# A gather ring of six slots where it had eight, and four output-weight units that stay on chip

### What does this kernel compute?

```python
merged = (jax.nn.sigmoid(ga) * (ya @ p['w_br_a']) + jax.nn.sigmoid(gb) * (yb @ p['w_br_b'])
          + jax.nn.sigmoid(gc) * (yc @ p['w_br_c']))
x = x + merged @ p['w_out']
x = x + _peer(_rmsnorm(x, p['norm2_g']), p['peer_wq'], p['peer_k1'], p['peer_k2'], p['peer_u'], p['peer_v'])
# in _peer, per block of tokens xb:
    ...
    act = jax.nn.gelu(jnp.einsum('td,thkd->thk', xb, u[experts]).astype(jnp.float32), approximate=False)
    return jnp.einsum('thk,thkd->td', (gates * act).astype(xb.dtype), v[experts])
```

### Which lines change?

The ring has six slots. The 4096 words per partition that this frees hold the first four of the eight units of `w_out` (4 x 1024 words). They are loaded once, during pass 0, by one 2 MB transfer with a semaphore of its own; pass 0 itself still takes its units from the six buffers. In the passes 1 to 3 the output projection reads units 0 to 3 there, and only units 4 to 7 pass through the double buffer. Which slots VectorE adds is still chosen by the slot's number modulo 8, so the share of the engines is as it was. The plan of slots over the points is unchanged.

```diff
-RING = 8
+RING = 6
+KEPT_UNITS = 4
...
         arena = sb("arena", [P, NT * ZW + 2048 + RING * 2 * D])
+        kept_o = sb("kept_o", [P, KEPT_UNITS, HALF * OC])
...
+            after_merge = NZ + 3 * KC
+            if after_merge <= i < after_merge + KEPT_UNITS:
+                return s["w_kept"], 16, kept_o[:, i - after_merge, :]
-            n = p * UNITS + i - (FIRST - EARLY)
+            n = p * (UNITS - KEPT_UNITS) + i + KEPT_UNITS - (FIRST - EARLY) - (KEPT_UNITS if i >= after_merge else 0)
             return w_in[n % 2], 16 * (FIRST // DEEP + n // 2 + 1), place(n % 2)
...
+            def load_kept():
+
+                sp.dma_start(kept_o[:, :, :], w_o[0:KEPT_UNITS].rearrange("k p n -> p k n")).then_inc(s["w_kept"], 16)
...
-                    first_weights({2: load_tables, 12: load_bias})
+                    first_weights({2: load_tables, 12: load_bias, NZ + 2 * EARLY: load_kept})
...
-                    weights(w_o, (HALF, OC), NO, s["o_mm"], NO * tiles_before(p), tiles)
+                    weights(w_o[KEPT_UNITS:NO], (HALF, OC), NO - KEPT_UNITS, s["o_mm"], NO * tiles_before(p) + KEPT_UNITS * tiles, tiles)
```

More of the change, by code:

```diff
@@ L111 @@
 PLAN = share_out()
-ON_VECTOR = {"z": (3, 7), (LAST, "z"): (1, 3, 5, 7), "b": (1, 5), "m": (1, 4, 6), (LAST, "m"): (1, 3, 5, 7), "o": tuple(range(RING)), "f": (2,)}
+ON_VECTOR = {"z": (3, 7), (LAST, "z"): (1, 3, 5, 7), "b": (1, 5), "m": (1, 4, 6), (LAST, "m"): (1, 3, 5, 7), "o": tuple(range(8)), "f": (2,)}
 KEPT_ROWS = list(range(0, TILES, NT))
@@ L124, in vector_slots @@
             for n in range(first, last):
-                if n % RING in ON_VECTOR.get((p, key[0]), ON_VECTOR.get(key[0], ())) and PK <= n % P < P - 1:
+                if n % 8 in ON_VECTOR.get((p, key[0]), ON_VECTOR.get(key[0], ())) and PK <= n % P < P - 1:
                     own.add(n)
@@ L208, in sb @@
             return ctx.enter_context(nc.sbuf_tensor(name, shape, dt))
-        names = STEPS + list(PRIMED) + OTHERS + [f"{name}{i}" for i in range(RING) for name in ("got", "free")]
+        names = STEPS + list(PRIMED) + OTHERS + ["w_kept"] + [f"{name}{i}" for i in range(RING) for name in ("got", "free")]
         s = {n: ctx.enter_context(nc.semaphore(n)) for n in names}
```

### Where does the old version spend its time?

One profiled execution on the slowest core, in us unless ns is written; L12 is line 12 of the kernel. 1 busy time (PEld: TensorE's weight loads), 2 busy tenths in 40 slices (PEclk: granted clock), 3 DMA queues, 4 the chain that ended last, 5 costly groups with the idle time before them and its releaser, 6 DMA issues.

```text
span 3481.3 us, 31357 instructions
## 1 busy us (share of the span) xinstructions
PE 3039.8 (87%) x9822; PEld 1756.1 (50%) x9822; DVE 2342.6 (67%) x5336; ACT 1073.2 (31%) x3251; POOL 1203.8 (35%) x1041
## 2 busy tenths in 40 slices
PE   8998989889969889889978989988998797777777
PEld 4787545446656544446655634443665463322222
DVE  1423888865576688875676879886667688854444
ACT  1211433442212424442213423443221333332222
POOL 0000433333343334343443433442334334444433
PEclk9999999999999999999998999997999899999999
DMA  6244999999999899999999999998999999999998
GB/s 232 82 155 164 412 410 416 374 366 416 420 412 402 324 421 421 392 365 407 420 419 399 405 381 399 401 385 289 404 420 419 390 378 416 412 422 421 421 421 351
DMA packets 202214, 1302.74 MB, mean 374 GB/s; under 512 B 23200, under 2 KB 27368, under 8 KB 69783
## 3 DMA queue, kind: packets, MB, share of 16 engines
q0 software_dynamic: 148704, 1083.47, 76.5%
q1 hardware_dynamic: 49431, 205.73, 15.2%
q10 hardware_dynamic: 3912, 11.54, 0.8%
HBM read 1286.43 MB, written 15.51 MB: 374 GB/s over the span
## 4 chain that ended last, share of the span: by engine, by line
PE 54%; DMA 26%; DVE 11%; ACT 4%; issue 3%; POOL 1%; DVEq 0%; ACTq 0%; SPq 0%; POOLq 0%
PE ps L938 23%; DMA arena<-uv,eidx 22%; PE ps L981 10%; PE ps L1194 5%; PE ps L1156 5%; DVE arena L1601 4%; PE ps L1160 3%; PE ps L1177 2%; DMA wbuf<-w_merge 2%; DMA wbuf<-w_o 1%; DVE xx L1556 1%; ACT wgt L1281 1%; PE ps L999 1%; ACT dgs L1288 1%; POOL arena L2099 1%
## 5 line engine op out<-in xcount | busy, mean ns | idle before, releaser
L2099 POOL DMA_INDIRECT arena<-uv,eidx x1032 | 1201.6, 1164 | 2147.2 <-PE ps L938 1598.3
L938 PE MATMUL ps<-arena,dgs 128*128 128x512 f32 x3196 | 1533.0, 622 | 276.8 <-ACT dgs L1288 263.9
L1601 DVE CUSTOM_DVE_ANT_0 arena<-arena,xx 128x1024 f32<-128x1024 f32 x1024 | 1239.8, 1222 | 610.1 <-DMA arena<-uv,eidx 598.4
L938 PEld LDWEIGHTS ps<-arena,dgs 128*128 128x128 f32 x3196 | 610.1, 197 | 1024.1 <-issue 610.3
L1269 ACT ACTIVATE gel<-dots 128x2 f32<-128x2 f32 x516 | 104.3, 202 | 1420.7 <-DVE dots L1601 1420.1
L981 PE MATMUL ps<-wbuf,xT 128*128 128x420 f32 (+1 forms) x992 | 370.1, 520 | 10.4 <-DMA wbuf<-w_z 9.6
L1556 DVE SCALAR_TENSOR_TENSOR xx<-arena,wgt,xx 128x1024 f32<-128x1024 f32 x225 | 288.3, 1281 | 60.1 <-ACT wgt L1281 57.5
L1288 ACT ACTIVATE dgs<-cst,wgt 128x128 f32<-128x128 f32 x799 | 286.9, 396 | 16.0
L1156 PE MATMUL ps<-xT,wbuf 128*128 128x256 f32 (+1 forms) x1216 | 281.2, 385 | 8.1 <-DMA wbuf<-w_merge 6.6
L981 PEld LDWEIGHTS ps<-wbuf,xT 128*128 128x128 f32 (+1 forms) x992 | 174.0, 178 | 206.0 <-issue 194.2
L1156 PEld LDWEIGHTS ps<-xT,wbuf 128*128 128x128 f32 x1216 | 230.3, 191 | 70.0 <-DMA wbuf<-w_merge 22.2
(11 more groups left out here) (378 smaller groups left out, 2198.6 us busy)
## 6 DMA issues: line engine op xcount, KB each, us to landing
wbuf<-w_merge SPq DMA_DIRECT2D x76, 768.0 KB, 8.5
wbuf<-w_z SPq DMA_DIRECT2D x54, 840.0 KB, 8.8
wbuf<-w_q SPq DMA_DIRECT2D x64, 512.0 KB, 7.8
arena<-uv,eidx POOLq DMA_INDIRECT x1032, 12.6
wbuf<-w_o SPq DMA_DIRECT2D x26, 512.0 KB, 8.0
arena<-w_z SPq DMA_DIRECT2D x10, 840.0 KB, 5.3
arena<-w_merge SPq DMA_DIRECT2D x8, 768.0 KB, 4.7
xin<-x_prompt SPq DMA_DIRECT2D x5, 1024.0 KB, 10.0
```

The costliest lines, as they stand in the source:

```text
L938: done = mm(ps[:, half, :], dgs[:, j, :], ring[:, j, row_], start=(q == 0), stop=(q == P - 1), skip_group_check=True)
L1601: v.tensor_tensor_reduce(ring[:, j, 0:D], ring[:, j, 0:D], x, 1.0, 0.0, ALU.mult, ALU.add, dots[:, j:j + 1]).then_inc(s["dotted"], 1)
L2099: g.indirect_dma_start(ring[:, j, :], None, uv, bass.IndirectOffsetOnAxis(ap=experts, axis=0)).then_inc(got[j], 16)
```

### How long did it take before?

| | |
|---|---|
| time, median of 3 (lowest to highest) | 3485.88 us (3483.05 to 3492.55) |
| the profiled execution's own time, its span | 3483.16 us, 3481.3 us |
| busy share of the span: PE, DVE, POOL, ACT | 87%, 67%, 35%, 31% |
| moved by DMA | 1302.74 MB, mean 374 GB/s |
| of it, the gathers (q0), share of 16 engines' span | 1083.47 MB, 76.5% |
| granted TensorE clock, mean | 0.961 |

### Did it help?

Change in run time: +3.4%.

The change made the kernel slower: 3607.16 us, median of 4 runs (3598.56 to 3623.57), where the kernel before took 3488.66 us beside it. The ratio is 1.0342, 95% interval [1.0316, 1.0368]. The profiled execution (3623.57 us) was the slowest of its four, so its stages add up to about 20 us more than the medians do.

What follows compares the result with a forecast made beforehand. It took the kernel, where the change acts, as bound by DMA and TensorE together. 3486 - 23 (saving) + 55 (passes) + 3 (tail) = 3521 us, range 3465 to 3600 us.

Steps and rivals of the forecast that it cites:

- The saving of the kept units: Output projection, passes 1 to 3: twelve fewer 512 KB loads and less TensorE waiting for weights together save 20 to 25 us.
- The passes: Gathers of the passes: six slots leave 5.9 us to land, fastest landing 5.4 us; cost 55 us over the passes.
- the case without slack: In the passes, if the hold had no slack: landing 7.5 us, 3.47 us a slot, 8% or some 170 us lost.
- The third: In the passes: about a third of the some 170 us taken, 55 us, as part of the hold is slack.
- The tail: In the tail: six slots leave 8.3 us to land, above 5.4 us, DMA nearly full; 3 us for searches at its start.
- Pass 0: In pass 0: the 2 MB load falls where DMA is half idle; the sum has no term for the shorter ring there.
- The strongest way to the other side: Over the kernel: shorter ring only shortens the DMA queue, saving stands alone, 3463 us; faster by over 0.3% was given 0.22.

### Why the prediction missed: the direction was right, the cost of two slots was over twice what was forecast

The main cause: the ring of six. Its slots are held until they have been added, so gathers are issued later and fewer of them are in flight, too few to keep the DMA engines full. With the ring of six alone, and every weight loaded as before, the kernel took 3624.19 us against 3492.24 us. That the number in flight matters by itself is shown with eight slots kept: with at most three gathers in flight the kernel took 3671.53 us, and with at most four 3491.85 us, as before. In the tail the kernel before had 5.2 gathers in flight on average and six slots had 3.2; at 3.6 (the cap of four) the tail still took 614.2 us, at 3.2 it took 641.4 us and at 2.8 (the cap of three) 691.0 us. The whole change took 3607.16 us, for 3488.66 us before.

- **The saving of the kept units, taken as 20 to 25 us: right.** It was said to be twelve loads of 512 KB fewer, and most of TensorE's 34.9 us of waiting for output weights. With those loads left out (constants in their place) and eight slots the kernel was 23.0 us faster, and TensorE waited 12.1 us. In the ring of six the units saved about 15 us by the two ratios (1.0387 without them, 1.0342 with them), whose intervals are too wide to tell that from 23 us.
- **The passes, taken as 55 us: the mechanism was right, the term too small, and it is the largest part of the miss.** The prediction split a slot's life (25.6 us for eight at one gather each 3.2 us) into 12.3 us of landing and 13.3 us of holding, and saw that six slots leave 5.9 us to land. Without slack in the hold it reckoned some 170 us, and took about a third. The measured term is 98 us with the ring alone (94 us in the change, which has the saving in it). After the change a gather went out each 3.33 us: a life of 20.0 us, of which 9.7 us landing, where the case without slack had supposed 7.5 us, and 10.3 us holding. So only 3 of the 13.3 us were slack. The third was not read from any row. The rows did say that VectorE had waited for its gather 246 times in 655; those waits became 356 in 654.
- **The tail, taken as 3 us: the step that failed outright.** The prediction found 8.3 us left to land, compared them with 5.4 us, the quickest landing of any gather in the passes, and called the DMA engines nearly full. The quickest landings are those with little ahead: in the passes of the kernel before, a gather issued with none in flight landed in 5.8 us at the median, with two in flight in 8.5 us and with four in 13.6 us. In the tail a cap of three in flight gave a landing of 7.9 us and only one gather each 2.87 us; a cap of four held the rate, one each 2.55 us, and the landing was 9.2 us. The 8.3 us lie between the two, and the rate was not held: six slots gave 8.4 us and one each 2.63 us. The tail grew by 29 us with the ring alone and by 39 us in the profile of the change.
- **Pass 0 was left out of the sum:** the first 40 slots are worked there, and the time until pass 1 grew by 13 us with the ring alone and by 7 us in the change.
- **The strongest way to the other side**, that a shorter ring only shortens the queue before the DMA engines and the saving stands alone at 3463 us, is half true. The landing did fall, from 12.3 to 9.7 us in the passes and from 13.3 to 8.5 us in the tail. With eight slots and a cap of four in flight a shorter queue was free. Two slots fewer went past that point.

The stated range ended at 3600 us, and the median lies 7 us above it.

The Trainium skill, "SBUF — State Buffer", section "The DMA setup-cost knee", states a fixed cost of about 2 us beside a transfer at 436 GB/s. By it one gather of 1.05 MB is estimated at 4.4 us, and by the same estimate two in flight would keep the engines full. This case measured 5.4 us for the quickest gather between 760 and 2860 us and lost 5.2% with three in flight, so the measurement decides: the time of a transfer by itself does not say how many must be in flight.

In the passes the average number in flight misleads. There it was 3.8 before and 2.9 in the change; but with at most seven slots in use it was 3.5 (median landing over interval) and cost 21 us, while the cap of four had 3.4 and cost none. What counts is how often few are in flight. Counted at every moment of the passes 1 to 3, from each gather's start to its landing (with seven slots in use one landing in eight is missing from the trace and is estimated from the DMA packets):

```
share of the time with   0 to 2      3      4    5 or more    passes 1 to 3, us
before                     18%     24%    22%      37%             2399.3
four in flight at most     17%     37%    46%       0%             2392.4
seven in use at most       20%     28%    37%      14%             2420.5
the change                 28%     47%    24%       1%             2493.4
six slots, none kept       28%     48%    24%       0%             2497.2
three in flight at most    31%     69%     0%       0%             2504.8
```

In the kernel before the DMA engines moved, weight loads among it, 245 GB/s while one gather was in flight, 359 with two, 396 with three, 413 with four and 419 with five. These rates and the change's shares give 378 GB/s for its passes, and it moved 377. The cap of four only took away the moments with five and more, which are worth little over four; a shorter ring, whose landed slots take up room, also adds moments with two and fewer. The rates are read beside the loss and were not set by an edit; at the cap of three they are lower at the same count (385 GB/s with three in flight).

What stays open is what the slower clock adds in the passes. TensorE was busy there for 2187 us in place of 2155 us with the same matmuls, so 32 of the 94 us are longer matmuls: its time at 1.2 GHz rose from 215 to 297 us. With the cap of three, where all eight slots were there, it was busy for 2186 us too, so the clock fell along with the gathers. No run kept it up in the passes. In the tail small extra matmuls did keep it up, and the time stayed.

### What carries over to other kernels?

Size a gather ring by both of its parts: the slots that are held from landing to use, and the gathers that must be in flight to keep the DMA engines full; the second is found by capping the flight alone, with a wait for the landing of gather n-k, at no cost in memory. Look at the share of the time in which few gathers are in flight, as the mean hides it. Compare what a shorter ring leaves for landing with the landing at the full rate under load, never with the quickest one in the trace. When rows show a term's upper bound and a count of waits that are already there, and nothing between, the range has to reach towards the bound.

### What did the runs show of the hardware that was not expected?

- The step between three and four gathers of 1 MB in flight is sharp: +5.2% with at most three, +0.01% with at most four, although with three in flight the landing took 7.9 us in the tail and each gather is 2.5 us of transfer at 421 GB/s (1.05 MB).
- The DMA share hardly tells a full DMA from a starved one: 1.01 at 421 GB/s, and 0.98 at 356 GB/s with three in flight. GB/s told them apart.
- In the passes of the kernel before, the DMA engines' rate rose with the gathers in flight, 359 GB/s with two, 396 with three, 413 with four and 419 with five, with the weight loads among them.
- TensorE's clock in the tail could be raised from 0.94 to 0.98 with three small matmuls per pair of slots, and the time did not follow (3609.08 us for 3607.16 us).
